# Norm rows spread in one pass, a second gate pair in used attention columns, paced residual loads, and the sample rows first in the last step

### What is the reference?

```python
H_A, DK, DV, CHUNK, N_META, CONV_W = 8, 128, 128, 64, 16, 3
D_MODEL, D_FF, ALPHA = 2048, 5632, 2 ** 0.25

def _layernorm(x, g, b):
    mu = jnp.mean(x, axis=-1, keepdims=True)
    var = jnp.mean(jnp.square(x - mu), axis=-1, keepdims=True)
    return (x - mu) * lax.rsqrt(var + LN_EPS) * g + b

def _layer(x, S0, buf, n_lead, lb, w_in, b_f, gnorm_g, conv_w, w_o,
           ln1_g, ln1_b, w_gate, w_up, w_down, ln2_g, ln2_b):
    q, zf, v, g, gate_b, gate_c, xin = jnp.split(x @ w_in, cuts, axis=-1)
    logf = jnp.logaddexp(jnp.log(lb), jnp.log1p(-lb) + jax.nn.log_sigmoid(zf + b_f))
    k = (1.0 - lb) * jax.nn.sigmoid(-(zf + b_f))
    # per head: S_t = diag(exp(logf_t)) S_{t-1} + k_t v_t^T, o_t = S_t^T silu(q_t)
    o, S = _gla_chunked(silu(q), k, v, logf, S0)
    o_a = o * lax.rsqrt(mean(o ** 2) + RMS_EPS) * gnorm_g * silu(g)
    full = jnp.concatenate([buf, gate_c * xin], axis=1)
    y_b = gate_b * sum(conv_w[j] * full[:, j:j + L] for j in range(CONV_W))
    mix = jnp.concatenate([o_a, y_b], axis=-1) @ w_o
    h = _layernorm(ALPHA * x + mix, ln1_g, ln1_b)
    ff = (jax.nn.silu(h @ w_gate) * (h @ w_up)) @ w_down
    out = _layernorm(ALPHA * h + ff, ln2_g, ln2_b)
    return out, S, full[:, -(CONV_W - 1):]

# x_prompt (4, 2048, 2048) with 16 meta tokens ahead of each sequence, x_sample (128, 4, 2048)
xp = _layernorm(concat([meta, x_prompt], 1), ln0_g, ln0_b); xs = _layernorm(x_sample, ln0_g, ln0_b)
```

### Which lines change?

- The row of ones is written by GpSimd instead of being read from the loaded constants. The two norm rows are loaded ahead of the constants, all eight spreading matmuls follow each other into eight banks, and ACT copies each bank out by itself. DVE applies the weights of tiles 0 and 1, then their biases, ahead of the small column copies.
- ACT copies a transposed tile out ahead of the norm work of a later tile. The second half of the v columns follows a tile by 4 steps instead of 2 after the first half, which itself comes one step sooner. All four v units are loaded at the start.
- Residual tiles 5, 6 and 8 are loaded after output units 0, 2 and 4.
- The second gate and up pair goes into the columns of the attention output that the units of tiles 0 and 1, and of 2 and 3, have used up, in four DMAs. The slots of the later units follow from that, and with them the order of the loads.
- In the last step the sample tile comes first. The last tile is now one of 128 rows, which DVE finishes alone in two halves.

```diff
-def v_items():
-    items = []
-    for t in range(NLN + 2):
-        if t < NLN:
-            items.append((t, 0))
-        if t >= 2:
-            items.append((t - 2, 1))
+V_LAG = 4
+def v_step(t):
+    items = [(t - V_LAG, 1)] if V_LAG <= t else []
+    if t == 1:
+        items.append((0, 0))
+    if 1 <= t < NLN:
+        items.append((t, 0))
     return items
-V_ITEMS = v_items()
-def v_step(t):
-    return [n for n, (tile, half) in enumerate(V_ITEMS) if tile + 2 * half == t - 1]
+V_ITEMS = [item for t in range(NLN + V_LAG) for item in v_step(t)]
...
-LN2_PARTS = [[(0, 2048)]] * 8 + [[(0, 1024), (1024, 2048)]]
+LAST_ORDER = [8, 0, 1, 2, 3, 4, 5, 6, 7]
+LN2_HALVES = [(0, 1024), (1024, 2048)]
...
-    if x >= 32:
-        return 2 * (x - 32), 8
-    return (x % 4, x // 4) if last else (x // 8, x % 8)
+    if last:
+        return (2 * x, 8) if x < 2 else ((x - 2) % 4, (x - 2) // 4)
+    return (2 * (x - 32), 8) if x >= 32 else (x // 8, x % 8)
...
+M_AT = 17
+GROWN_ORDER = [2, 0, 3, 4, 1]
...
+    if u < U_GROWN:
+        return 1
+    return M_AT if u == U_GROWN else GROWN_ORDER[(u - U_GROWN - 1) % 5]
...
+    if s == M_AT:
+        return [103, 104]
...
+        one_row = C2s[0:1].rearrange("p h s -> p (h s)")
...
+            if unit_slot(u) == M_AT:
+                return aT[:, 8:16, OC:OC + 512].rearrange("p r (m j c) -> p m r j c", m=2, j=2)
...
-            e.wait_ge(ld_cst, 16)
-            e.wait_ge(ld_row, 32)
-            for x in range(4):
-                ins = e.matmul(ps[:, 4 + x, :], lhsT=ones[0:1, :], rhs=lnrow[:, 512 * x:512 * (x + 1)], start=True, stop=True)
-            ins.then_inc(bc_t.sem)
-            e.wait_ge(bc_a, 1)
-            for x in range(4, 8):
-                ins = e.matmul(ps[:, x, :], lhsT=ones[0:1, :], rhs=lnrow[:, 512 * x:512 * (x + 1)], start=True, stop=True)
-            ins.then_inc(bc_t.sem)
-            e.wait_ge(ld_vec, 64)
-            e.transpose(out=ps[:, 1, 0:56], in_=vecs[0:56, :], identity=ident[:56, :56]).then_inc(vec_t)
-            e.wait_ge(ld_sc, 16)
-            for j in range(8):
-                ins = e.transpose(out=ps[:, 0, j * 32:(j + 1) * 32], in_=scin[:, j * 128:(j + 1) * 128], identity=ident[:32, :32])
-            ins.then_inc(sct_t)
-            for t in range(NLN + 3):
+            e.wait_ge(rows_one, 1)
+            e.wait_ge(ld_row, 16)
+            for x in range(8):
+                if x == 4:
+                    e.wait_ge(ld_row2, 16)
+                e.matmul(ps[:, (4 + x) % 8, :], lhsT=one_row, rhs=lnrow[:, 512 * x:512 * (x + 1)], start=True, stop=True).then_inc(bc_t.sem)
+            for t in range(NLN + V_LAG):
                 if t < NLN:
                     ln0_T(t)
                 if t == 0:
+                    e.wait_ge(bc_b, 4)
+                    e.wait_ge(ld_vec, 64)
+                    e.transpose(out=ps[:, 1, 0:56], in_=vecs[0:56, :], identity=ident[:56, :56]).then_inc(vec_t)
+                    e.wait_ge(ld_sc, 16)
+                    for j in range(8):
+                        ins = e.transpose(out=ps[:, 0, j * 32:(j + 1) * 32], in_=scin[:, j * 128:(j + 1) * 128], identity=ident[:32, :32])
+                    ins.then_inc(sct_t)
+                elif t == 1:
                     e.wait_ge(sct_a, 1)
                     e.wait_ge(vec_c, 1)
-                for n in v_step(t):
-                    v_group(n)
+                for item in v_step(t):
+                    v_group(V_ITEMS.index(item))
...
+            e.dma_start(out=lnrow[:, 0:2048], in_=ln0_g.rearrange("(o c) -> o c", o=1)).then_inc(ld_row, 16)
+            e.dma_start(out=lnrow[:, 2048:4096], in_=ln0_b.rearrange("(o c) -> o c", o=1)).then_inc(ld_row2, 16)
             e.dma_start(out=cst[:], in_=consts_d).then_inc(ld_cst, 16)
...
-            e.wait_ge(bc_t.sem, bc_t.at["A"])
-            act(lnA, ps[:, 4:8, :].rearrange("p b c -> p (b c)"), AF.Copy).then_inc(bc_a)
+            for x in range(4):
+                e.wait_ge(bc_t.sem, bc_t.at[x])
+                act(lnA[:, 512 * x:512 * (x + 1)], ps[:, 4 + x, :], AF.Copy).then_inc(bc_a)
             ln0_norm(0)
-            e.wait_ge(bc_t.sem, bc_t.at["B"])
-            act(lnB, ps[:, 4:8, :].rearrange("p b c -> p (b c)"), AF.Copy).then_inc(bc_b)
             ln0_norm(1)
-            e.wait_ge(sct_t, 1)
-            act(scT.rearrange("p j s -> p (j s)"), ps[:, 0, 0:256], AF.Copy).then_inc(sct_a)
-            for t in range(NLN + 4):
+            for x in range(4):
+                e.wait_ge(bc_t.sem, bc_t.at[4 + x])
+                act(lnB[:, 512 * x:512 * (x + 1)], ps[:, x, :], AF.Copy).then_inc(bc_b)
+            for t in range(NLN + V_LAG + 1):
+                if t < NLN:
+                    ln0_evac(t)
+                if t == 0:
+                    e.wait_ge(sct_t, 1)
+                    act(scT.rearrange("p j s -> p (j s)"), ps[:, 0, 0:256], AF.Copy).then_inc(sct_a)
                 if t + 2 < NLN:
                     ln0_norm(t + 2)
-                if t < NLN:
-                    ln0_evac(t)
-                for n in v_step(t - 1):
-                    v_evac(n)
+                for item in v_step(t - 1):
+                    v_evac(V_ITEMS.index(item))
...
+            for p, t in enumerate(LAST_ORDER[:8]):
+                q, R = p % 4, OWN_TILES[t][1]
+                rstd(sm_[q], mv_[q], R, y_mv, y_lg, y_rs, p)
+                e.wait_ge(y_rs.sem, y_rs.at[p])
                 act(sm_[q][:R, 1:2], sm_[q][:R, 3:4], AF.Copy, scale=sm_[q][:R, 0:1]).then_inc(y_nb.sem)
-                e.wait_ge(y_nb.sem, y_nb.at[t])
-                for a0, a1 in LN2_PARTS[t]:
-                    act(resid[t][:R, a0:a1], resid[t][:R, a0:a1], AF.Identity,
-                        scale=sm_[q][:R, 0:1], bias=sm_[q][:R, 1:2]).then_inc(y_xn.sem)
+                e.wait_ge(y_nb.sem, y_nb.at[p])
+                act(resid[t][:R], resid[t][:R], AF.Identity, scale=sm_[q][:R, 0:1], bias=sm_[q][:R, 1:2]).then_inc(y_xn.sem)
+            rstd(sm_[0], mv_[0], 128, y_ag, y_lg, y_rs, 8)
...
             ln0_stats(0)
+            e.wait_ge(ld_cst, 16)
+            e.tensor_copy(out=identb[:], in_=ident)
             ln0_stats(1)
+            ln0_weight(0)
+            ln0_weight(1)
+            ln0_bias(0)
+            ln0_bias(1)
             e.wait_ge(vec_t, 1)
             e.tensor_copy(out=bfr, in_=ps[:, 1, 0:8])
             e.tensor_copy(out=gn, in_=ps[:, 1, 8:16])
             for i in range(3):
                 e.tensor_copy(out=cw[:, :, i], in_=ps[:, 1, 16 + 8 * i:24 + 8 * i])
             e.tensor_copy(out=lp[:].rearrange("p r h -> p (r h)"), in_=ps[:, 1, 40:56]).then_inc(vec_c)
-            e.wait_ge(ld_cst, 16)
-            e.tensor_copy(out=identb[:], in_=ident)
             e.wait_ge(vec_c, 1)
             scalar(bfneg, bfr, -1.0, ALU.mult)
             tensor(oml, lp[:, 1, :], lp[:, 0, :], ALU.subtract).then_inc(lb_d)
-            ln0_out(0)
-            ln0_out(1)
             for t in range(2, NLN):
                 ln0_stats(t)
-                ln0_out(t)
+                ln0_weight(t)
+                ln0_bias(t)
...
+                for p, t in enumerate(LAST_ORDER):
+                    q, R = p % 4, OWN_TILES[t][1]
                     units = [(first + x, dn_tile(x, True)[0]) for x in range(34) if dn_tile(x, True)[1] == t]
                     add_down(*units[0], t)
                     for i in range(1, len(units)):
                         add_down(*units[i], t)
-                        ln2_stats(*units[i - 1], t)
-                    ln2_stats(*units[-1], t).then_inc(y_bn.sem)
-                    e.wait_ge(y_bn.sem, y_bn.at[t])
+                        ln2_stats(*units[i - 1], t, q)
+                        if i == 2:
+                            ln2_gain(p - 1)
+                    ln2_stats(*units[-1], t, q).then_inc(y_bn.sem)
+                    e.wait_ge(y_bn.sem, y_bn.at[p])
                     e.bn_aggr(out=mv_[q][:R, :], in_=stt_[q][:R].rearrange("p a b -> p (a b)")).then_inc(y_ag.sem)
-                    e.wait_ge(y_ag.sem, y_ag.at[t])
-                    scalar(sm_[q][:R, 3:4], mv_[q][:R, 0:1], -1.0, ALU.mult).then_inc(y_mv.sem)
-                    if t > 0:
-                        ln2_gain(t - 1)
-                ln2_gain(8)
+                    e.wait_ge(y_ag.sem, y_ag.at[p])
+                    if p < 8:
+                        scalar(sm_[q][:R, 3:4], mv_[q][:R, 0:1], -1.0, ALU.mult).then_inc(y_mv.sem)
                 e.wait_ge(ld_B, 48)
-                for i, (a0, a1) in enumerate(LN2_PARTS[8]):
+                for a0, a1 in LN2_HALVES:
+                    fused(resid[7][:, a0:a1], resid[7][:, a0:a1], mv_[0][:, 0:1], lnA[:, a0:a1], ALU.subtract, ALU.mult).then_inc(y_g.sem)
+                e.wait_ge(y_rs.sem, y_rs.at[8])
+                for i, (a0, a1) in enumerate(LN2_HALVES):
                     e.wait_ge(y_g.sem, y_g.at[8 + i])
-                    tensor(resid[8][:64, a0:a1], resid[8][:64, a0:a1], lnB[:64, a0:a1], ALU.add).then_inc(y_bl.sem)
```

(121 more changed lines are left out.)

10 lines of the change are left out of this document (2 added, 8 removed).

### What does the profiler show before the change?

How to read it: one execution, slowest core, us unless ns; L and a number is a source line. 1 busy time by engine, 2 the same in 40 slices (tenths; PEclk the granted TensorE clock), 3 DMA queues, 4 the chain that set the end, 5 groups by cost and what they waited for, 6 DMA issues and landing times.

```text
span 1858.3 us, 27929 instructions; the slowest of 8 cores (1844.3 to 1858.3 us)
## 1 busy us (share of the span) xinstructions
PE 1760.6 (95%) x10913; PEld 1002.9 (54%) x10913; DVE 902.2 (49%) x1295; ACT 395.5 (21%) x709; POOL 230.8 (12%) x170
## 2 busy tenths in 40 slices
PE   4899999999999989969999999999999999999984
PEld 2454666666666644446455554555555555656532
DVE  5994355544444487851344545342333424251179
ACT  1444465333333210251000000000000000000023
POOL 1000211111111000034200000000000000000024
PEclk9999999999999999989999999999999999999988
DMA  7730998887778799083749585746363544536213
GB/s 150 190 137 15 100 83 71 76 76 73 70 71 77 116 240 165 2 91 53 118 73 174 98 154 101 164 70 86 51 91 52 85 71 66 88 49 91 51 63 147
DMA packets 286121, 176.56 MB, mean 95 GB/s; under 512 B 142875, under 2 KB 275155, under 8 KB 280981
## 3 DMA queue, kind: packets, MB, share of 16 engines
q0 software_dynamic: 245504, 115.35, 50.9%
q1 hardware_dynamic: 40193, 59.01, 10.3%
q10 hardware_dynamic: 296, 0.41, 0.1%
HBM read 272.14 MB, written 17.97 MB: 156 GB/s over the span
## 4 chain that ended last, share of the span: by engine, by line
PE 85%; DVE 6%; issue 4%; DMA 3%; ACT 1%; DVEq 0%; ACTq 0%; POOL 0%; POOLq 0%
PE ps L717 18%; PE ps L801 18%; PE ps L804 17%; PE ps L841 15%; PE ps L760 5%; PE ps L533 4%; PE ps L696 3%; DVE arC L1158 2%; DMA arB<-w_o 2%; DVE stt L1164 1%; DVE arC L1150 1%; PE ps L647 1%; DMA arA<-w_up 1%; ACT arC L854 0%; DMA slots<-w_down 0%
## 5 line engine op out<-in xcount | busy, mean ns | idle before, releaser
L717 PE MATMUL ps<-arB,slots 128*128 128x363 bf16 (+1 forms) x2304 | 373.1, 318 | 0.0
L1150 DVE TENSOR_TENSOR arA<-misc,ps 128x363 bf16<-128x363 f32 x132 | 70.4, 533 | 547.9 <-ACT misc L854 547.9
L717 PEld LDWEIGHTS ps<-arB,slots 128*128 128x128 bf16 x2304 | 221.6, 98 | 128.2 <-issue 9.1
L854 ACT ACTIVATE misc<-ps 128x363 f32<-128x363 f32 (+4 forms) x151 | 73.0, 483 | 884.1 <-PE ps L804 876.8
L1150 DVE TENSOR_TENSOR arC<-arC,ps 128x512 f32<-128x512 f32 x320 | 218.1, 686 | 74.6 <-PE ps L841 65.6
L841 PE MATMUL ps<-slots,arA 128*128 128x512 bf16 (+1 forms) x1008 | 232.9, 381 | 2.3 <-DVE arC L1150 1.2
L801 PE MATMUL ps<-arB,slots 128*128 128x363 bf16 (+1 forms) x1296 | 216.0, 320 | 9.6 <-ACT arB L854 9.6
L804 PE MATMUL ps<-arB,slots 128*128 128x363 bf16 (+1 forms) x1200 | 197.7, 318 | 0.0
L801 PEld LDWEIGHTS ps<-arB,slots 128*128 128x128 bf16 x1296 | 126.2, 98 | 86.2 <-issue 14.5
L841 PE MATMUL ps<-arA 128*128 128x512 bf16 (+1 forms) x576 | 143.6, 380 | 15.7 <-DMA slots<-w_down 9.0
L841 PEld LDWEIGHTS ps<-slots,arA 128*128 128x128 bf16 (+1 forms) x1008 | 92.3, 99 | 119.7 <-issue 18.1
(11 more groups left out here) (174 smaller groups left out, 1620.1 us busy)
## 6 DMA issues: line engine op xcount, KB each, us to landing
slots<-w_in POOLq DMA_DIRECT2D x55, 512.0 KB, 9.2
arC<-xo SPq DMA_DIRECT2D x16, 1024.0 KB, 8.8
slots<-w_down POOLq DMA_DIRECT2D x14, 1024.0 KB, 9.3
slots<-w_gate POOLq DMA_DIRECT2D x13, 1024.0 KB, 13.8
slots<-w_up POOLq DMA_DIRECT2D x12, 1024.0 KB, 9.5
arA<-w_up POOLq DMA_DIRECT2D x9, 1024.0 KB, 9.6
arC<-xp SPq DMA_DIRECT2D x8, 1024.0 KB, 8.9
arA<-w_gate POOLq DMA_DIRECT2D x8, 1024.0 KB, 14.5
```

Source lines behind the costliest of these rows:

```text
L717: ins = e.matmul(ps[:, own_bank(kind, j, gi), 0:c1 - c0], lhsT=wv[:, k, :], rhs=xnT[:, k, c0:c1], start=(k == 0), stop=(k == KC - 1))
L854: return e.activation(out=out, in_=in_, func=func, bias=bias, scale=scale)
L1150: return e.tensor_tensor(out=out, in0=in0, in1=in1, op=op)
```

### How long did it take before?

| what | before |
|---|---|
| median of three runs | 1862.42 us (1861.72 to 1862.43) |
| the profiled execution, its own time | 1859.87 us |
| its span, slowest core (all eight: 1844.3 to 1858.3) | 1858.3 us |
| PE busy | 1760.6 us, 95% |
| DVE busy | 902.2 us, 49% |
| ACT busy | 395.5 us, 21% |
| POOL busy | 230.8 us, 12% |
| chain that ended last: PE, DVE, issue, DMA, ACT | 85%, 6%, 4%, 3%, 1% |
| granted clock of the slowest core | 0.987 |

### Did it help?

Run time went down by 1.4%.

| what | before | after |
|---|---|---|
| median | 1862.07 us (4 runs) | 1836.47 us (4 runs) |
| ratio of after to before | | 0.9857, 95% interval 0.9837 to 0.9876 |
| span of the slowest core, profiled | 1858.3 us | 1834.4 us |
| spans of all cores | 1844.3 to 1858.3 | 1825.4 to 1834.4 |
| PE busy | 1760.6 us, 95% | 1761.2 us, 96% |

The kernel is 1.43% faster, between 1.24% and 1.63%, or 25.6 us on the medians of the table. PE is busy for as long as before: all of the gain is PE's idle time. So the profiles are read by stages.

What follows compares the result with a forecast made beforehand. PE bounds most of the span, so only its idle or lower-clock places can pay: 12, 2, 8 and 5 sum to 27 us, taking 1862.4 to about 1835.5, said as 1836; range 1829 to 1847.

Steps and rivals of the forecast that it cites:

- The start: Kernel start: DVE's third statistics 9 us sooner, ACT's copy order and v halves 3 us more for PE; 12 us.
- The first gate steps: First gate steps: second pair asked for over 15 us sooner, and ACT's copy moves up with PE's work; 8 us.
- The output projection: Output projection: PE's 3.66 us wait for `w_o` and lower-clock restart; same bytes still move before that unit; 2 of about 8.
- The end: Kernel's tail: no ACT pass, four half-tile operations of about 1.2 us replace four DVE operations taking 8.96; 5 us.
- The strongest way to the other side: Later gate units load late, early v units delay row tiles: costs 35 us against 27, giving 1870; slower, chance 0.03.

### Why the prediction came out right, and which of its terms did not

The forecast was 1836 us, and 1836.47 was measured. The main cause of the gain is the earlier start of VectorE: the first norm's rows are spread in one pass, right after they are loaded, so that its pipeline over 18 tiles begins 9.9 us sooner (third statistics at 27.99 us instead of 37.93). With this part alone put back, the z matmuls, which follow that pipeline, began 10.2 us later, and the kernel took 1845.33 and 1849.09 us. Second comes the earlier load of the second gate and up pair, with 6.5 us on the median core; the last step adds 2.1.

- **The start, counted as 12, of which 9 for the spreading and 3 for the order of the v stage.** Measured 12.1: 10.2 for the spreading and 1.9 for the order, each by putting that part back alone. VectorE's first tiles decide when PE can begin. It takes 7.8 us for a tile, and PE needs as much for its own work on one, so PE does not make up for a late start, and the offset reaches the end of the stage nearly whole. In the later tiles PE hardly waits: VectorE has ended its last tile 27 us before the z matmuls begin (152.97 and 179.95 us). PE's own order counts as well. With the order of the v stage put back the third statistics came at 26.87 us, sooner than with the change, and the z matmuls still came later. The rows came at 3.69 us, not near 9 as the forecast had it. What used up part of that was a wait of 7.72 us for the constants, now loaded behind the rows.
- **The first gate steps, counted as 8.** Measured 7.6 on the slowest cores and 6.5 on the median core. With the second gate and up pair put back at its old place the time was 1842.16 us, 6.2 more than the kernel without the pacing on the same chip. The wait for the pair was 4.72 us again, and the 16 matmuls behind took 5.01 us instead of 2.63. The price came from the slowest core, whose wait of 7.39 us was the longest of the eight (the others waited 2.1 to 6.0), and so the median core won less. The forecast also said that ACT's copy, for which the next step waits, moves up with PE's work. It did: that wait went from 5.12 to 4.17 us, with one of 0.83 us for VectorE ahead of it.
- **The output projection, counted as 2 of about 8.** This step failed. The measured stretch is 0.7 us shorter on the median core and 1.6 on the slowest, inside its scatter. With the pacing of the residual loads taken out the time is 1835.95 us and the wait for the `w_o` unit (one load of output weights) 3.48 us against 3.71 with it. So no part of the gain can be given to the pacing, though an effect of 1 or 2 us either way is not excluded. No row gives the 8 either: before, the slowest core's stretch was 6.4 us longer than the shortest of the eight (133.0 and 126.6). The reason that the forecast itself gave, that the same bytes move before that unit, would have made the term zero. The rows bear it out, since the last paced load is issued at 665.27 us and the unit lands at 681.82; a stronger delay of the loads was not tried.
- **The end, counted as 5.** The part pays, but the term was more than twice too large: the last step is 2.1 us shorter on the median core (2.4 on the slowest). The tail did get 4.7 us shorter (10.5 instead of 15.2 from the last aggregate), but 2.3 of them are the gain of the tile before (the product with the norm's weight), which only moved ahead of that aggregate. So the stretch from the first matmul to it took 74.9 us, against 72.5. The forecast did not price what the move costs: the gain now stands in the middle of a tile, where ACT's result for the tile before is not ready. With the gain put back behind the statistics a tile took 7.64 us instead of 8.02, that stretch 68.6 and the tail 15.1 again, and the whole last step 83.9 us instead of 85.2. The tail's four half-tile operations were taken at 1.2 us each; with POOL's last addition beside them the first two took 2.3 each. The Trainium skill (GPSIMD Engine Reference, Specifications) says that GpSimd shares its SBUF interfaces with VectorE and contends with VectorE instructions of two SBUF inputs. The trace agrees with that, with 4.58 us partly beside POOL and 2.47 without.
- **The strongest way to the other side** was that the later gate units, held back by the moved pair, arrive late. They did not: from the first down matmul to the last step the kernel takes 862.6 us, as before (862.7). And the early v units hardly held up the row tiles: with two of them loaded later again, and the old order of the v stage, the third statistics came 1.1 us sooner.

The terms as counted gave 27 (1862.4 less 27 is 1835.4, said as 1836), the slowest cores' stretches give 23.9 and the medians of the times 25.6. So the nearness of the forecast owes something to chance: three terms were too large, by 0.4 to 2.6 us on the slowest cores and by 1.3 to 2.9 on the median core, and the slowest core's time has a spread of its own. Most of that spread lies in the output projection. It takes 126.9 us on some cores and up to 131.6 on others of the same execution, and which cores these are changes from one execution to the next. One likely cause can be read from the windows of two cores of the changed kernel. Core 3 waited 3.71 us for the `w_o` unit, and its granted clock then fell below 1; core 0 waited 1.4 us and kept it. The columns are: stretch, its length, busy time and instructions of PE, weight load, DVE, ACT and POOL, granted clock, DMA share, GB/s.

```profile
678.00:684.00 6.00, 2.29 (x14) 1.13 (x14) 5.79 (x4) 0.00 (x0) 0.00 (x0) 0.79 1.15 158
684.00:690.00 6.00, 6.00 (x31) 2.66 (x28) 5.79 (x4) 0.00 (x0) 0.88 (x1) 0.92 1.20 165
```

```profile
674.00:684.00 10.00, 8.60 (x55) 4.05 (x52) 9.58 (x7) 0.00 (x0) 0.88 (x1) 1.00 1.18 180
684.00:694.00 10.00, 10.00 (x48) 4.48 (x46) 9.69 (x6) 0.00 (x0) 0.00 (x0) 1.00 1.07 192
```

A granted clock of 1 is TensorE's 2.4 GHz, and a value between is a stretch that was partly at 1.2 GHz. The wait is 2.3 us longer on core 3 and its output projection 4.5 us (131.4 against 126.9). Why some cores get that unit late is open.

### What carries over to other kernels?

When one engine's first tiles decide when another can begin, and both need the same time for a tile, look at what the first instruction waits for: an offset there comes back nearly whole, here 10 us from the order of three small loads, eight matmuls and the first operations behind them. Price a moved instruction not only at its new place, but by what it now waits for and by what it now runs beside. And when a transfer is paced, look whether the delayed loads are still issued ahead of the one that is wanted: here they were, and no gain was to be seen.

### What did the runs show of the hardware?

- A DVE operation with both inputs in SBUF hardly advances while POOL adds two SBUF tiles. Two such operations over 128x1024 in f32 took 2.47 us alone, 4.58 with an overlap of 2.3 us, and 6.71 with one of 5.4. In the last case the first of them had begun 0.23 us ahead of POOL's addition, which then took 5.40 us instead of 4.50. Both engines' times fit, within 0.3 us, a reading in which the one that comes second waits until the other's operation has ended (half of 2.47, then 4.50, then half of 2.47 make 6.97); no run tested it by itself. Statistics of one SBUF input, beside POOL at 1822.55 in the changed kernel, took 1.28 us for two, as they did in the kernel before at 1780.63, ahead of POOL's first addition.
- A longer wait cost more than itself. Of eight cores in one execution, those that waited 1.4 to 1.7 us for the `w_o` unit took 126.9 to 127.1 us for the output projection, and those that waited 3.4 to 3.9 us took 130.3 to 131.6.
- A group of 16 gate matmuls takes 2.63 us at the full clock. On the slowest cores, behind waits of 4.17 us (changed kernel) and 4.72 us (pair put back), it took 5.01, close to twice as long.
